# A ring of six raw weight places, and another order of work in the recurrent iterations

## The chip, the cores and the metric

The kernel runs on one core of a Trainium2 chip. The metric is the device time of one execution in microseconds (us), median of several runs.

## The reference, cut to what matters

A decoder trunk of two layers in float32 for 256 tokens of width 1024. The first layer's mixer is a gated DeltaNet, the second's a sparse attention; each layer ends with a SwiGLU block of hidden width 2816 and a small embedding product. The change touches the DeltaNet alone:

```
proj = rms_norm(h) @ w_in          # q, k, v: 4096 columns; z: 2048; beta, a: 32
q, k, v = silu(causal_conv4(proj[qkv]));  q, k L2-normed
for each of 16 heads, chunks of tokens:
    A = tril(beta * (k k^T) * decay, -1) + I
    u, w = A^-1 [beta v, beta k exp(gcum)]
    v_new = u - w S;  o = (q exp(gcum)) S + (q k^T * decay) v_new
    S = S exp(g_last) + (k decayed)^T v_new
o = rms_norm(o) * silu(z);  out = o @ w_out
```

## The kernel before, in words

Every engine has a program written out by hand, in order, with counting semaphores between them. Products of activations and weights are made from two halves of each number: the weights land raw in `w_raw` (`raw[:, q]`, two places of 128x2048 floats), ScalarE copies them to `w_hi` in a rounded format, VectorE writes the rest `raw - hi` to `w_lo`, and TensorE makes three products for each piece. One such 128x2048 piece is a unit. `hi_done` and `lo_done` count the splits, `unit_done` the units that TensorE has used. SyncE loads unit u when unit u-2 has been split (`lo_done`), into the same of two places.

The q, k, v stage has 16 units (0 to 15). In it TensorE makes unit u, while ScalarE and VectorE split the next and do the convolution of the last. GpSimd starts small transfers (`small_transfers`) when units 0 and 1 have landed.

Then come four recurrent iterations `delta(j)`, each for four heads and both chunks `c` of 128 tokens. An iteration has a head (products of keys `keys`, decay rows and columns `decay_rows`, `decay_cols`, whose exponentials ScalarE takes into `dA` and `dQ`), six levels v = 1 to 6 that build the inverse W of A block by block, and a tail with the state and the output. A level runs on TensorE as

```
y_products(v, 0); z_products(v - 1, 1); turned(v, 0); z_part(v - 1)
z_products(v, 0); y_products(v, 1); turned(v, 1)
```

The `y_products(v+1, 0)` that opens the next level waits for VectorE's `update(v, 0)`, which waits for `z_products(v, 0)`. VectorE's level is `y_out(v, 0)`, `update(v-1, 1)`, extra work, `update(v, 0)`, `y_out(v, 1)`. ScalarE's level is `w_packed(v, 0)`, the copy `turned(v, 0)`, `a_packed`, `w_packed(v, 1)`, the copy `turned(v, 1)`, extra work.

Between these lies the projection of z, the gate: iteration j makes units 2j and 2j+1 of the z stage in eight parts, `z_part(0)` to `z_part(7)`, six in the levels and two in the tail. A part needs one quarter (128x512) of a split unit. Before the change ScalarE splits unit 2j in the tail of the iteration before (four quarters in one place), and unit 2j+1 in its levels 1 to 3; VectorE does the rest of the quarter that ScalarE made in level v in its level v+1. Also between them lies the output of the previous iteration: `o_squares`, `o_root`, `o_scaled` and, in the tail, `o_turned` and the splits of it. The arrays of the iterations lie in `gdn`, which is empty in the q, k, v stage but for its end.

Lines of the profile: TensorE's `y_products` L680, `turned` and other transposes L448, `z_products` L698, `z_part` L469 to L471, `keys` L639, units of the q, k, v stage L453 to L455; VectorE's `update` L1640, `y_out` L1631, quarter L1654, `triangles` L1583, `o_scaled` L1723 and L1727; ScalarE's `turned` L1167, quarter L1163, `w_packed` L1172.

Of the kernel before, what the change touches and what calls it, by code (L numbers as in the profile page):

```python
# [44 lines left out]
QKV_BANKS = (1, 2, 3, 7)  # L45

# [10 lines left out]
def build(nc, x, p, mix_pre_norm, mix_post_norm, ffn_pre_norm, ffn_post_norm, gdn_w_in, gdn_conv_w, gdn_a_log,  # L57
          gdn_dt_bias, gdn_o_norm, gdn_w_out, kv_norm, kv_w, cmp_pos, cmp_w1, cmp_w2, nsa_w_qg, nsa_w_o,
          ffn_w_in, ffn_w_out, ple_w_in, ple_w_gate, out):
    with ExitStack() as ctx:  # L60
# [161 lines left out]
        landed = [sem("landed0"), sem("landed1")]  # L222
        S = {}
        for name in ("wt_act wt_dve hi_done lo_done hi_first lo_first unit_done x_in x_in1 w_first vec0_in vec_in small_in gain_in "
# [5 lines left out]
                     "y_ps y_sb t_ps t_sb ap_sb wp_sb zq_hi z_ps w_upd u_ps vn_sb fv_sb s_ps s_sb ks_ps r1_sb o_ps o_sb o_sq on_dve on_root on_rec ot_sb "  # L230
# [74 lines left out]
        def _(sp):  # L305
# [138 lines left out]
        def _(pe):  # L444
# [182 lines left out]

            def delta(j):

                def keys(c):  # L630
                    pe.wait_ge(S["silu_done"], 10 + 2 * j if j < 2 else 16)
                    if j == 0:
                        pe.wait_ge(S["conv_done"], 15)
                    else:
                        pe.wait_ge(S["vn_sb"], 2 * j)
                        pe.wait_ge(S["o_sb"], 2 * j)
# [6 lines left out]
                def decay_rows(c):  # L643
                    pe.wait_ge(S["gtri_done"], 2 * j + c + 1)
                    if c == 1 and j >= 2:
                        pe.wait_ge(S["olo_done"], 2 * j - 2)
                    for n in range(4):
                        last = mm(bank((4, 0)[c], 4, P)[:, n, :], gtri[:, c, n, :], tri_gt[:, :], start=True, stop=True)
                    last.then_inc(S["dA_ps"], 1)

                def decay_cols(c):
                    o = bank((5, 1)[c], 4, P)
                    mm(o, causb[:, :], over(identb[:, :], 1, 4), start=True, stop=False, skip_group_check=True)
                    mm(o, tri_gt[:, :], gtri[:, c], start=False, stop=True, skip_group_check=True).then_inc(S["dQ_ps"], 1)
# [65 lines left out]
                decay_cols(1)  # L720
                y_products(0, 0)
# [11 lines left out]
                for v in range(1, LV):  # L733
# [6 lines left out]
                    turned(v, 1)  # L740
                z_products(LV - 1, 1)
# [11 lines left out]
                for n in range(4):  # L753
# [7 lines left out]
                z_part(7)  # L761
# [250 lines left out]
        def _(act):  # L1012
# [9 lines left out]
            def split(stage, q, i=0):  # L1022
# [6 lines left out]
                A(whi[:, q, 0:n], raw[:, q, 0:n], ACT.Copy).then_inc(S["hi_done"], 1)  # L1029
# [117 lines left out]
            A(sm[6], balog[:, :, 0:HV], ACT.Exp, scale=-1.0).then_inc(S["ba_act"], 1)  # L1147
            taps(14)
            split("z", 0)
# [5 lines left out]
            def delta(j):  # L1155

                def quarter(u, part):
                    q = u % 2
                    if part == 0:
                        act.wait_ge(landed[q], 16 * (u - q) + 16 + 16 * q)  # L1160
                        act.wait_ge(S["unit_done"], u - 1)
                    c4 = slice(part * 512, (part + 1) * 512)
                    A(whi[:, q, c4], raw[:, q, c4], ACT.Copy).then_inc(S["hi_done" if part == 3 else "zq_hi"], 1)  # L1163
# [23 lines left out]
                for c in range(2):  # L1187
                    act.wait_ge(S["dA_ps"], 2 * j + c + 1)
                    A(dA[:, c], bank((4, 0)[c], 4, P), ACT.Exp).then_inc(S["dA_ex"], 1)
# [8 lines left out]
                for v in range(1, LV):  # L1198
# [6 lines left out]
                    if v == 1 and j:  # L1205
                        o_squares(1, j - 1)
                    if v <= 3:
                        quarter(U0["z"] + 2 * j + 1, v - 1)
                    if v == 3:
# [241 lines left out]
        def _(dve):  # L1451
# [3 lines left out]
            def split(stage, q, i=0):  # L1455
# [4 lines left out]
                V.tensor_tensor(wlo[:, q, 0:n], raw[:, q, 0:n], whi[:, q, 0:n], ALU.subtract).then_inc(S["lo_done"], 1)  # L1460
# [148 lines left out]
            split("z", 0)  # L1609
# [3 lines left out]
            def delta(j):  # L1613
# [33 lines left out]
                def quarter(u, part):  # L1647
                    q = u % 2
                    if part == 3:
                        dve.wait_ge(S["hi_done"], u + 1)  # L1650
                    else:
                        dve.wait_ge(S["zq_hi"], 3 * (u - U0["z"] - 1) + part + 1)
                    c4 = slice(part * 512, (part + 1) * 512)
                    last = V.tensor_tensor(wlo[:, q, c4], raw[:, q, c4], whi[:, q, c4], ALU.subtract)  # L1654
                    if part == 3:
                        last.then_inc(S["lo_done"], 1)

                keys_decayed(0)
                keys_decayed(1)
                scores_decayed(0)  # L1660
# [5 lines left out]
                for v in range(1, LV):  # L1666
# [4 lines left out]
                    if v == 1:  # L1671
# [360 lines left out]
```

## Time and profile before

| | |
|---|---|
| median of 3 runs (lowest to highest) | 1041.1 us (1041.1 to 1044.58) |
| the profiled execution | 1046.21 us |
| its span | 1044.2 us |
| busy: TensorE, VectorE, ScalarE | 971.8, 590.0, 523.9 us |
| mean granted TensorE clock | 0.981 of full speed |

The profile is that of one execution. A timeline row gives the start, the duration, the engine, the line, what is written and read, how many instructions were merged, and in brackets how long the engine had been idle and whom it waited for.

### The profile page before, as it was taken

What the parts mean: (1) busy time and instruction counts of PE and PEld (TensorE: products, weight loads), DVE (VectorE), ACT (ScalarE), POOL (GpSimd) and SP (SyncE); (2) the same over time, 40 slices, a digit from 0 to 9 for tenths busy, and PEclk for the clock granted to TensorE, in tenths of its full rate; (3) what the DMA queues carried; (4) which work ended last, traced back from release to release, by engine and by line L of the source; (5) the groups of instructions that cost most, each with busy time, mean ns of one, the idle gap of its engine ahead of it and who ended that gap; (6) DMA issues with size and microseconds to landing.
All of it is one profiled execution on the core that took longest, in us unless ns stands there. A gap on an engine that the chain in (4) does not pass through costs nothing.

```text
span 1044.2 us, 14423 instructions
## 1 busy us (share of the span) xinstructions
PE 971.8 (93%) x5405; PEld 807.2 (77%) x5405; DVE 590.0 (57%) x989; ACT 523.9 (50%) x912; POOL 23.1 (2%) x47
## 2 busy tenths in 40 slices
PE   6899998888888999999999899979999899999998
PEld 5788977777777877888888779966667688888876
DVE  4757874656555655555544677255663555554455
ACT  5555555565656445544443566135563644444353
POOL 6000000000000000000000000000000000000000
PEclk9899999999999999999999999977999899999999
DMA  7544412010101546777554645330002356555543
GB/s 236 183 152 144 139 41 68 17 64 18 65 21 63 178 155 207 237 222 240 191 191 151 207 142 161 99 129 0 1 1 81 111 175 197 184 178 182 181 161 121
DMA packets 105753, 138.27 MB, mean 132 GB/s; under 512 B 4569, under 2 KB 76514, under 8 KB 105698
## 3 DMA queue, kind: packets, MB, share of 16 engines
q1 hardware_dynamic: 103200, 130.04, 38.9%
q0 software_dynamic: 2160, 7.36, 2.1%
q8 instruction: 37, 0.61, 0.2%
q10 hardware_dynamic: 338, 0.12, 0.0%
q14 instruction: 18, 0.15, 0.0%
HBM read 136.45 MB, written 1.05 MB: 132 GB/s over the span
## 4 chain that ended last, share of the span: by engine, by line
PE 76%; DVE 10%; ACT 9%; issue 2%; DMA 2%; ACTq 0%; SPq 0%; DVEq 0%
PE ps L469 15%; PE ps L471 14%; PE ps L470 14%; PE ps L448 4%; DVE w_lo L1460 4%; PE ps L453 3%; ACT w_hi L1029 3%; PE ps L454 3%; PE ps L455 3%; PE ps L680 2%; PE ps L941 2%; PE ps L698 2%; PE ps L981 1%; PE ps L905 1%; PE ps L937 1%
## 5 line engine op out<-in xcount | busy, mean ns | idle before, releaser
L1460 DVE TENSOR_TENSOR w_lo<-w_raw,w_hi 128x2048 fp32r<-128x2048 f32 (+2 forms) x117 | 259.6, 2219 | 242.9 <-ACT w_hi L1029 242.8
L1029 ACT ACTIVATE w_hi<-w_raw 128x2048 fp32r<-128x2048 f32 (+2 forms) x117 | 216.9, 1854 | 256.3 <-PE ps L471 155.5
L469 PE MATMUL ps<-w_hi,x_hi 128*128 128x512 f32 x480 | 194.6, 405 | 13.3 <-DVE w_lo L1460 5.0
L471 PE MATMUL ps<-w_hi,x_lo 128*128 128x512 f32 x480 | 188.3, 392 | 0.0
L470 PE MATMUL ps<-w_lo,x_hi 128*128 128x512 f32 x480 | 188.0, 392 | 0.0
L469 PEld LDWEIGHTS ps<-w_hi,x_hi 128*128 128x128 f32 x480 | 90.7, 189 | 36.4 <-DVE w_lo L1460 10.0
L471 PEld LDWEIGHTS ps<-w_hi,x_lo 128*128 128x128 f32 x480 | 90.6, 189 | 19.8
L470 PEld LDWEIGHTS ps<-w_lo,x_hi 128*128 128x128 f32 x480 | 90.9, 189 | 16.7
L453 PE MATMUL ps<-x_hi,w_hi 128*128 128x256 f32 x320 | 93.2, 291 | 4.0 <-DVE w_lo L1460 3.7
L454 PE MATMUL ps<-x_lo,w_hi 128*128 128x256 f32 x320 | 91.7, 287 | 0.0
L455 PE MATMUL ps<-x_hi,w_lo 128*128 128x256 f32 x320 | 91.6, 286 | 0.0
L469 PE MATMUL ps<-w_hi,big 128*128 128x512 f32 x224 | 88.2, 394 | 2.2 <-DVE w_lo L1460 1.3
L471 PE MATMUL ps<-w_hi,big 128*128 128x512 f32 x224 | 87.3, 390 | 0.0
L470 PE MATMUL ps<-w_lo,big 128*128 128x512 f32 x224 | 87.2, 389 | 0.0
L453 PEld LDWEIGHTS ps<-x_hi,w_hi 128*128 128x128 f32 x320 | 62.7, 196 | 7.3 <-DVE w_lo L1460 3.9
L448 PE MATMUL ps<-ident,scr 128*128 128x128 f32 x296 | 50.7, 290 | 15.0 <-ACT scr L1172 9.1
L454 PEld LDWEIGHTS ps<-x_lo,w_hi 128*128 128x128 f32 x320 | 62.6, 196 | 0.0
L455 PEld LDWEIGHTS ps<-x_hi,w_lo 128*128 128x128 f32 x320 | 62.6, 196 | 0.0
L448 PEld LDWEIGHTS ps<-ident,scr 128*128 128x128 f32 x296 | 37.6, 149 | 21.5 <-ACT scr L1172 12.2
L469 PEld LDWEIGHTS ps<-w_hi,big 128*128 128x128 f32 x224 | 42.0, 188 | 12.7 <-DVE w_lo L1460 2.9
L1285 ACT ACTIVATE scr<-ps,rstd_col 128x256 f32<-128x256 f32 x44 | 20.6, 473 | 58.3 <-PE ps L471 58.3
L471 PEld LDWEIGHTS ps<-w_hi,big 128*128 128x128 f32 x224 | 42.0, 188 | 8.9
(308 smaller groups left out, 1491.2 us busy)
## 6 DMA issues: line engine op xcount, KB each, us to landing
w_raw<-in_ffn_w_in SPq DMA_DIRECT2D x88, 512.0 KB, 4.7
w_raw<-in_gdn_w_in SPq DMA_DIRECT2D x48, 512.0 KB, 4.8
w_raw<-in_ffn_w_out SPq DMA_DIRECT2D x40, 512.0 KB, 3.9
w_raw<-in_gdn_w_out SPq DMA_DIRECT2D x16, 512.0 KB, 4.5
w_raw<-in_ple_w_gate SPq DMA_DIRECT2D x16, 512.0 KB, 4.6
w_raw<-in_kv_w SPq DMA_DIRECT2D x12, 512.0 KB, 4.5
qkvT<-in_cmp_w POOLq DMA_DIRECT2D x8, 512.0 KB, 5.4
w_raw<-in_nsa_w_qg SPq DMA_DIRECT2D x8, 512.0 KB, 4.4
```

Of the source, the lines that this page charges most:

```text
L448: return nc.tensor.transpose(o, i, ident[:, :])
L453: mm(o, whi[:, q, col:col + P], xh(k), start=start, stop=False, skip_group_check=True)
L454: mm(o, whi[:, q, col:col + P], xl(k), start=False, stop=False, skip_group_check=True)
L455: return mm(o, wlo[:, q, col:col + P], xh(k), start=False, stop=stop, skip_group_check=True)
L469: mm(o, hi, w_h, start=first and kk == 0, stop=False, skip_group_check=True)
L470: mm(o, hi, w_l, start=False, stop=False, skip_group_check=True)
L471: return mm(o, lo, w_h, start=False, stop=end and kk == n - 1, skip_group_check=True)
L680: last = mm(bank((4, 0)[c], 2, P)[:, n, :], a_, r, start=True, stop=True)
L698: last = mm(bank(2 + c, 2, P)[:, n, :], TTp[:, c, n, :] if v else even0[:, :], yb[:, c, n, :], start=True, stop=True)
L941: mm(s1[:, b, :], qf[half, r // 2, P:T], kf[half, b, :], start=b == 0, stop=False, skip_group_check=True)
L1029: A(whi[:, q, 0:n], raw[:, q, 0:n], ACT.Copy).then_inc(S["hi_done"], 1)
L1460: V.tensor_tensor(wlo[:, q, 0:n], raw[:, q, 0:n], whi[:, q, 0:n], ALU.subtract).then_inc(S["lo_done"], 1)
```

## The change

The raw weights of the q, k, v stage get a ring of six places: the two old ones and four in `gdn[0:8192]`. SyncE asks for units 1 to 5 at once, and for unit u when unit u-6+1 has been counted as split. The small transfers wait for unit 3 as well.

In the iterations, ScalarE and VectorE split the z units a quarter at a time, and only quarter 0 of the next iteration is split in the tail. ScalarE makes quarter m = 8j + 1 in level 1, 2 in level 2, 3 and 4 in level 3, 5 in level 5, 6 and 7 in level 6. VectorE makes the rest of quarter v in level v, ahead of `update(v, 0)`; 6 after `y_out(6, 1)`; 7 in the tail. `z_part(6)` moves ahead of `z_products(6, 1)`. The decay rows of the next iteration, and their exponentials, move into the tail; the head begins without a wait for the output; the tail's output product is cut in two (first the part of the state, then that of `vn`); `o_squares(1)` moves from level 1 to the tail, `qdec` from level 1 to level 4; the scaled values `bv` are made from PSUM ahead of the copy `vn`. At the end of the last iteration the first unit of the output projection is split after the first output.

```diff
@@ -261,6 +264,14 @@
             j, n = divmod(head, 4)
             return 2 * j + n if n < 2 else HK + 2 * j + n - 2
+
+        def ring_raw(u):
+
+            s = u % RING
+            return raw[:, s, :] if s < 2 else gdn[:, 2048 * (s - 2):2048 * (s - 1)]
+
+        def ring_count(u):
+            return 32 * (u // RING) + (16 if u % RING == 0 else 32)
         block = ctx.enter_context(nc.Block())
...
             sp.dma_start(first[:, 4:8, :], source("qkv", 0, 0)[:, 4:8, :]).then_inc(landed[0], 16)
-            load("qkv", 0, 1)
-            for u in range(2, 2 * PAIRS["qkv"]):
-                sp.wait_ge(S["lo_done"], u - 1)
-                load("qkv", u // 2, u % 2)
+            for u in range(1, 2 * PAIRS["qkv"]):
+                if u >= RING:
+                    sp.wait_ge(S["lo_done"], u - RING + 1)
+                dst, src = ring_raw(u).rearrange("p (k n) -> p k n", n=UW), source("qkv", u // 2, u % 2)
+                for part in (slice(0, 4), slice(4, 8)):
+                    sp.dma_start(dst[:, part, :], src[:, part, :]).then_inc(ring[u % RING], 16)
             def stream(stage):
                 for u in range(2 * PAIRS[stage]):
...
+                pool.wait_ge(ring[3], 32)
                 pool.dma_start(wba[:, :, :], win[:, :, 6144:6176]).then_inc(S["small_in"], 16)
...
+            def decay_rows(j, c):
+
+                pe.wait_ge(S["gtri_done"], 2 * j + c + 1)
+                if c == 0 and j >= 2:
+                    pe.wait_ge(S["olo_done"], 2 * j - 2)
+                for n in range(4):
+                    last = mm(bank((0, 4)[c], 4, P)[:, n, :], gtri[:, c, n, :], tri_gt[:, :], start=True, stop=True)
+                last.then_inc(S["dA_ps"], 1)
+
             def delta(j):
...
                 def y_products(v, c):
                     if v == 0:
+                        pe.wait_ge(S["dA_ex"], 2 * j + 2)
                         pe.wait_ge(S["a_sb"], 2 * j + c + 1)
                     else:
...
                 def z_part(part):
                     q, kk = divmod(part, 4)
-                    if kk == 0:
+                    if kk < 3:
+                        pe.wait_ge(S["zq_lo"], 3 * (2 * j + q) + kk + 1)
+                    else:
...
@@ -710,14 +730,13 @@
                     if kk == 3:
                         last.then_inc(S["unit_done"], 1)
+                if j == 0:
+                    decay_rows(0, 0)
+                    decay_rows(0, 1)
                 keys(0)
-                decay_rows(0)
-                keys(1)
-                decay_rows(1)
-                if j >= 2:
-                    pe.wait_ge(S["olo_done"], 2 * j - 3)
                 decay_cols(0)
...
                     turned(v, 1)
+                z_part(6)
                 z_products(LV - 1, 1)
...
                 last.then_inc(S["s_ps"], 1)
-                for n in range(4):
-                    last = mm(bank(1, 4, P)[:, n, :], dQ[:, 0, n, :], vn[:, 0, n, :], start=True, stop=True)
-                last.then_inc(S["o_ps"], 1)
-                z_part(6)
+                z_part(7)
+                pe.wait_ge(S["vn_sb"], 2 * j + 1)
                 pe.wait_ge(S["s_sb"], j + 1)
                 for n in range(4):
                     last = mm(bank(4, 4, P)[:, n, :], qkvT[:, HK + 2 * j + n // 2, P:T], Ss[:, n, :], start=True, stop=True)
                 last.then_inc(S["ks_ps"], 1)
-                z_part(7)
+                for n in range(4):
+                    last = mm(bank(1, 4, P)[:, n, :], dQ[:, 0, n, :], vn[:, 0, n, :], start=True, stop=True)
+                last.then_inc(S["o_ps"], 1)
+                if j < 3:
+                    decay_rows(j + 1, 0)
                 pe.wait_ge(S["r1_sb"], j + 1)
                 pe.wait_ge(S["w_upd"], 14 * j + 14)
                 for n in range(4):
                     last = mm(bank(2, 4, P)[:, n, :], W[:, 1, n, :], bv[:, 1, n, :], start=True, stop=True)
                 last.then_inc(S["u_ps"], 1)
-                pe.wait_ge(S["vn_sb"], 2 * j + 2)
                 pe.wait_ge(S["qdec_sb"], j + 1)
                 for n in range(4):
-                    mm(bank(3, 4, P)[:, n, :], eq[:, n, :], Ss[:, n, :], start=True, stop=False)
-                    last = mm(bank(3, 4, P)[:, n, :], dQ[:, 1, n, :], vn[:, 1, n, :], start=False, stop=True)
+                    mm(bank(3, 4, P)[:, n, :], eq[:, n, :], Ss[:, n, :], start=n == 0, stop=False, skip_group_check=True)
+                if j < 3:
+                    decay_rows(j + 1, 1)
+                pe.wait_ge(S["vn_sb"], 2 * j + 2)
+                for n in range(4):
+                    last = mm(bank(3, 4, P)[:, n, :], dQ[:, 1, n, :], vn[:, 1, n, :], start=False, stop=n == 3,
+                              skip_group_check=True)
                 last.then_inc(S["o_ps"], 1)
...
-                act.wait_ge(landed[q], i * 32 + (16 * U0[stage] + 16 + 16 * q))
+                if stage == "qkv":
+                    act.wait_ge(ring[u % RING], ring_count(u))
+                else:
+                    act.wait_ge(landed[q], i * 32 + (16 * U0[stage] + 16 + 16 * q - RING_OFF))
...
+            def z_quarter(m):
+                if m < 32:
+                    quarter(U0["z"] + m // 4, m % 4)
+
             taps(14)
-            split("z", 0)
+            z_quarter(0)
...
-                        quarter(U0["z"] + 2 * j + 1, 3)
                     if v == 4 and j:
                         act.wait_ge(S["on_dve"], j)
                         A(ost[:, 1], ost[:, 1], ACT.Sqrt).then_inc(S["on_root"], 1)
+                    for m in ((), (1,), (2,), (3, 4), (), (5,), (6, 7))[v]:
+                        z_quarter(8 * j + m)
                 if j:
                     o_split_hi_part(j - 1, (5, 0))
                 act.wait_ge(S["s_ps"], j + 1)
                 A(Ss, bank(2, 4, P), ACT.Copy).then_inc(S["s_sb"], 1)
-                for part in range(4):
-                    quarter(U0["z"] + 2 * j + 2, part)
-                o_out(0, j)
-                o_squares(0, j)
                 if j == 0:
                     for u in (13, 14, 15):
                         silu_qkv(u)
@@ -1227,11 +1252,25 @@
                 act.wait_ge(S["unit_done"], U0["z"] + 2 * j + 2)
                 for a in range(TT):
                     A(zs[:, a], bank(6 + a, 4, P), ACT.Silu).then_inc(S["zs_sb"], 1)
-                o_out(1, j)
                 if j < 3:
                     table(ACT.Exp)
+                o_out(0, j)
+                z_quarter(8 * j + 8)
+                if j < 3:
+                    decay_a(j + 1, 0)
+                o_squares(0, j)
+                if j < 3:
+                    decay_a(j + 1, 1)
                 else:
-                    o_squares(1, 3)
+                    for part in range(4):
+                        quarter(U0["gout"], part)
+                o_out(1, j)
+                o_squares(1, j)
+
+            def decay_a(j, c):
+
...
@@ -1668,30 +1711,29 @@
                     if v == 1:
                         values_scaled(1)
                     update(v - 1, 1)
-                    if v == 1:
+                    if v < 6:
+                        z_quarter(8 * j + v)
+                    if v in (2, 3) and j < 3:
+                        triangles(j + 1, v - 2)
+                    if v == 3 and j:
+                        o_root(j - 1)
+                    if v == 4:
                         dve.wait_ge(S["eq_ex"], j + 1)
                         e4 = eq.rearrange("p (k r) s -> p k r s", r=2)
                         V.tensor_tensor(e4, over(qkvT[:, 2 * j:2 * j + 2, P:T], 2, 2), e4, ALU.mult).then_inc(S["qdec_sb"], 1)
-                    if v in (2, 3):
-                        quarter(U0["z"] + 2 * j + 1, v - 2)
-                        if j < 3:
-                            triangles(j + 1, v - 2)
-                    if v == 4:
-                        quarter(U0["z"] + 2 * j + 1, 2)
-                        quarter(U0["z"] + 2 * j + 1, 3)
-                    if v == 3 and j:
-                        o_root(j - 1)
                     if v >= 5 and j:
                         o_scaled(j - 1, v - 5)
                     update(v, 0)
                     y_out(v, 1)
...
                 update(LV - 1, 1)
...
                 if j == 0:
                     dve.wait_ge(S["cum_act"], 2)
-                V.tensor_tensor(bv[:, 0], vn[:, 0], over(faft[:, 0, 4 * j:4 * j + 4], 2, P), ALU.mult).then_inc(S["fv_sb"], 1)
+                V.tensor_tensor(bv[:, 0], bank(4, 4, P), over(faft[:, 0, 4 * j:4 * j + 4], 2, P), ALU.mult).then_inc(S["fv_sb"], 1)
+                V.tensor_copy(vn[:, 0], bank(4, 4, P)).then_inc(S["vn_sb"], 1)
+                z_quarter(8 * j + 7)
                 if j:
                     o_split_lo_part(j - 1, (5, 0))
                 dve.wait_ge(S["ks_ps"], j + 1)
@@ -1704,8 +1746,11 @@
                 last.then_inc(S["r1_sb"], 1)
                 dve.wait_ge(S["u_ps"], 2 * j + 2)
                 V.tensor_copy(vn[:, 1], bank(2, 4, P)).then_inc(S["vn_sb"], 1)
-                for part in range(4):
-                    quarter(U0["z"] + 2 * j + 2, part)
+                if j < 3:
+                    z_quarter(8 * j + 8)
+                else:
+                    for part in range(4):
+                        quarter(U0["gout"], part)
             def o_root(j):
```

## Rows read from the trace of the kernel before

**Rows 1.** The page: its head, and busy time by engine.
```profile
span 1044.2 us, 14423 instructions
PE 971.8 (93%) x5405; PEld 807.2 (77%) x5405; DVE 590.0 (57%) x989; ACT 523.9 (50%) x912; POOL 23.1 (2%) x47
```
**Rows 2.** The chain that ended last, around unit 2: start, duration, what.
```profile
16.37 9.43 DMA w_raw<-in_gdn_w_in
...
30.18 0.58 PE ps L453
```
**Rows 3.** Busy time by stretch: stretch and length, engines' busy time (instructions), granted clock, DMA share, GB/s.
```profile
12.00:13.00 1.00, 1.00 (x6) 1.00 (x5) 0.63 (x3) 1.00 (x2) 0.33 (x2) 1.00 0.00 0
...
26.30:30.10 3.80, 0.18 (x2) 0.00 (x0) 2.27 (x2) 2.16 (x3) 0.00 (x0) 0.81 0.89 309
30.10:35.50 5.40, 5.32 (x25) 5.32 (x26) 3.67 (x8) 3.22 (x5) 0.00 (x0) 0.50 0.66 211
35.50:38.40 2.90, 2.90 (x25) 2.80 (x24) 2.90 (x7) 0.57 (x1) 0.00 (x0) 1.00 0.20 30
```
**Rows 4.** TensorE's waits, 130 to 335 us: who for whom, total, times, longest.
```profile
PE ps L448 <- ACT scr L1172: 9.1, 10, 1.2
```
**Rows 5.** Timeline of TensorE from level 3 to level 4 of iteration 1.
```profile
203.49 0.38 PE L448 MATMUL ps<-ident,scr 128*128 128x128 f32 x2
203.72 0.71 PE L680 MATMUL ps<-gdn,scr 128*128 128x128 f32 x4
204.44 0.68 PE L698 MATMUL ps<-gdn 128*128 128x128 f32 x4
205.68 0.44 PE L448 MATMUL ps<-ident,scr 128*128 128x128 f32 x2 [0.56 <-ACT scr L1172]
```
**Rows 6.** Timeline of ScalarE in iteration 1.
```profile
195.70 0.62 ACT L1163 ACTIVATE w_hi<-w_raw 128x512 fp32r<-128x512 f32 x1
...
203.91 0.38 ACT L1167 ACTIVATE gdn<-ps 128x256 f32<-128x256 f32 x1 [1.29 <-PE ps L448]
204.19 1.14 ACT L1163 ACTIVATE w_hi<-w_raw 128x512 fp32r<-128x512 f32 x2
```
**Rows 7.** Timeline of VectorE, levels 2 to 5 of iteration 1.
```profile
196.35 0.69 DVE L1654 TENSOR_TENSOR w_lo<-w_raw,w_hi 128x512 fp32r<-128x512 f32 x1 [0.43 <-ACT w_hi L1163]
...
201.26 0.68 DVE L1654 TENSOR_TENSOR w_lo<-w_raw,w_hi 128x512 fp32r<-128x512 f32 x1
201.86 0.68 DVE L1583 TENSOR_TENSOR gdn<-small,tri_le 128x512 f32<-128x512 f32 x1
...
203.24 0.42 DVE L1640 TENSOR_TENSOR gdn<-gdn,ps 128x256 f32<-128x256 f32 x1 [0.56 <-PE ps L698]
...
210.60 0.20 DVE L1723 RECIPROCAL o_stats<-o_stats 128x8 f32<-128x8 f32 x1 [0.27 <-ACT o_stats L1213]
210.84 1.14 DVE L1727 SCALAR_TENSOR_TENSOR gdn<-gdn,o_stats 128x128 f32<-128x128 f32 x4
```
**Rows 8.** Timeline of TensorE, level 6 of iteration 1 to level 1 of iteration 2.
```profile
217.46 0.38 PE L448 MATMUL ps<-ident,scr 128*128 128x128 f32 x2
218.41 0.68 PE L698 MATMUL ps<-gdn 128*128 128x128 f32 x4 [0.57 <-ACT gdn L1167]
218.93 1.06 PE L745 MATMUL ps<-gdn 128*128 128x128 f32 x8
...
231.81 0.46 PE L639 MATMUL ps<-qkvT 128*128 128x128 f32 x2 [0.78 <-ACT gdn L1241]
...
241.77 0.69 PE L680 MATMUL ps<-gdn,scr 128*128 128x128 f32 x4 [0.46 <-ACT scr L1180]
```
**Rows 9.** Timeline: VectorE before the first iteration, TensorE after the last, and at 384 us.
```profile
132.06 2.28 DVE L1460 TENSOR_TENSOR w_lo<-w_raw,w_hi 128x2048 fp32r<-128x2048 f32 x1
...
335.83 0.47 PE L469 MATMUL ps<-w_hi,o_split 128*128 128x512 f32 x1 [0.40 <-issue]
...
384.38 0.47 PE L469 MATMUL ps<-w_hi,x_hi 128*128 128x512 f32 x1 [1.81 <-DVE x_lo L1480]
```

More of the change, by code:

```diff
@@ L45 @@
 QKV_BANKS = (1, 2, 3, 7)
+RING = 6
+RING_OFF = 160
 def unit_width(stage, u):
@@ L222, in build @@
         landed = [sem("landed0"), sem("landed1")]
+        ring = landed + [sem(f"ring{i}") for i in range(2, RING)]
         S = {}
@@ L626, in _ @@
             mm(bank(6, 2, 32)[:, 1, :], tri_gt[:, :], gflat, start=True, stop=True).then_inc(S["cum_ps"], 1)
+            def decay_rows(j, c):
[5 more added lines that the diff above has]
+                last.then_inc(S["dA_ps"], 1)
             def delta(j):
                 def keys(c):
-                    pe.wait_ge(S["silu_done"], 10 + 2 * j if j < 2 else 16)
+                    if j < 2 and c == 0:
+                        pe.wait_ge(S["silu_done"], 10 if j == 0 else 16)
                     if j == 0:
                         pe.wait_ge(S["conv_done"], 15)
-                    else:
-                        pe.wait_ge(S["vn_sb"], 2 * j)
+                    elif c == 1:
                         pe.wait_ge(S["o_sb"], 2 * j)
@@ L641, in keys @@
                     last.then_inc(S["kq_ps"], 1)
[L643 to L646, printed above, removed]
-                    for n in range(4):
-                        last = mm(bank((4, 0)[c], 4, P)[:, n, :], gtri[:, c, n, :], tri_gt[:, :], start=True, stop=True)
-                    last.then_inc(S["dA_ps"], 1)
                 def decay_cols(c):
+                    if c == 1 and j:
+                        pe.wait_ge(S["o_sb"], 2 * j - 1)
                     o = bank((5, 1)[c], 4, P)
@@ L711, in z_part @@
                         last.then_inc(S["unit_done"], 1)
+                if j == 0:
+                    decay_rows(0, 0)
+                    decay_rows(0, 1)
                 keys(0)
-                decay_rows(0)
-                keys(1)
-                decay_rows(1)
-                if j >= 2:
-                    pe.wait_ge(S["olo_done"], 2 * j - 3)
                 decay_cols(0)
                 decay_cols(1)
+                keys(1)
                 y_products(0, 0)
@@ L1025, in split @@
                 n = unit_width(stage, i * 2 + q) if isinstance(i, int) else 4 * NW
[L1026 removed]
+                if stage == "qkv":
+                    act.wait_ge(ring[u % RING], ring_count(u))
+                else:
+                    act.wait_ge(landed[q], i * 32 + (16 * U0[stage] + 16 + 16 * q - RING_OFF))
                 if not isinstance(u, int) or u >= 2:
                     act.wait_ge(S["unit_done"], u - 1)
[L1029 removed]
+                A(whi[:, q, 0:n], ring_raw(u) if stage == "qkv" else raw[:, q, 0:n], ACT.Copy).then_inc(S["hi_done"], 1)
             act.wait_ge(S["cst_dve"], 1)
@@ L1147, in _, with quarter @@
             A(sm[6], balog[:, :, 0:HV], ACT.Exp, scale=-1.0).then_inc(S["ba_act"], 1)
+            def quarter(u, part):
+                q = u % 2
+                if part == 0:
+                    act.wait_ge(landed[q], 16 * (u - q) + 16 + 16 * q - RING_OFF)
+                    act.wait_ge(S["unit_done"], u - 1)
+                c4 = slice(part * 512, (part + 1) * 512)
+                A(whi[:, q, c4], raw[:, q, c4], ACT.Copy).then_inc(S["hi_done" if part == 3 else "zq_hi"], 1)
+            def z_quarter(m):
+                if m < 32:
+                    quarter(U0["z"] + m // 4, m % 4)
             taps(14)
-            split("z", 0)
+            z_quarter(0)
             taps(15)
@@ L1155, in delta @@
             def delta(j):
[L1157 to L1163, printed above, removed]
                 def turned(v, c):
@@ L1186, in delta @@
                     A(even(W[:, c], 1), even(over(ident[:, :], 1, 4), 1), ACT.Copy).then_inc(S["w_init"], 1)
-                for c in range(2):
-                    act.wait_ge(S["dA_ps"], 2 * j + c + 1)
-                    A(dA[:, c], bank((4, 0)[c], 4, P), ACT.Exp).then_inc(S["dA_ex"], 1)
+                if j == 0:
+                    decay_a(0, 0)
+                    decay_a(0, 1)
                 for c in range(2):
@@ L1204, in delta @@
                     turned(v, 1)
[L1205 to L1209, printed above, removed]
-                        quarter(U0["z"] + 2 * j + 1, 3)
                     if v == 4 and j:
@@ L1459, in split @@
                 dve.wait_ge(S["hi_done"], u + 1)
-                V.tensor_tensor(wlo[:, q, 0:n], raw[:, q, 0:n], whi[:, q, 0:n], ALU.subtract).then_inc(S["lo_done"], 1)
+                V.tensor_tensor(wlo[:, q, 0:n], ring_raw(u) if stage == "qkv" else raw[:, q, 0:n], whi[:, q, 0:n],
+                                ALU.subtract).then_inc(S["lo_done"], 1)
             for t, v in ((rows, 0.0), (ident[:, :], 0.0), (epsc[:, 0:1], EPS), (epsc[:, 1:2], 1.0), (ones[:, :], 1.0),
@@ L1608, in _, with quarter, z_quarter @@
             conv(15)
-            split("z", 0)
+            def quarter(u, part):
+                q = u % 2
+                if part == 3:
+                    dve.wait_ge(S["hi_done"], u + 1)
+                else:
+                    dve.wait_ge(S["zq_hi"], 3 * (u - U0["z"]) + part + 1)
+                c4 = slice(part * 512, (part + 1) * 512)
+                V.tensor_tensor(wlo[:, q, c4], raw[:, q, c4], whi[:, q, c4],
+                                ALU.subtract).then_inc(S["lo_done" if part == 3 else "zq_lo"], 1)
+            def z_quarter(m):
+                if m < 32:
+                    quarter(U0["z"] + m // 4, m % 4)
+            z_quarter(0)
             dve.wait_ge(S["cum_act"], 2)
@@ L1645, in values_scaled @@
                                     ALU.mult).then_inc(S["bv_sb"], 1)
[L1647 to L1656, printed above, removed]
                 keys_decayed(0)
+                scores_decayed(0)
                 keys_decayed(1)
-                scores_decayed(0)
                 y_out(0, 0)
```

10 lines of the change are left out of this document (6 added, 4 removed).

## The prediction, made before the changed kernel was run

> **What bounds the kernel now.** I read the page first, then the busy time by stretches of 25 us, then the chain and the waits of the two stages that the change touches, and last the timelines of one iteration, engine by engine. The page says that TensorE is busy 971.8 of 1044.2 us [rows 1]; no TensorE product is removed by the change (the decay rows and the output product are only moved and cut), so what can be gained is waiting time of TensorE and time at a low clock. In the q, k, v stage there is one place with both. The chain shows unit 2's load taking 9.43 us from its issue at 16.37, and its products only at 30.18 [rows 2]. The stretches show TensorE all but idle from 26.3 to 30.1, then at a granted clock of 0.50 (its level of 1.2 GHz) until 35.5 [rows 3]. In the iterations (about 129 to 335 us) TensorE waits little: most for ScalarE's `w_packed` (10 waits, 9.1 us; [rows 4]), the rest are small, some 25 us in all of about 206. One iteration lasts 52.2 us, the distance of two `keys` rows (179.6 to 231.8; [rows 8] has the second).
>
> **The ring: a gain of 6.1 us.** Before, unit 2 isn't asked for until unit 0 is split, and the DMA engines stand idle at 12 to 13 us [rows 3]. With the ring it is asked for at once. Unit 1 is in by 12 us, when the engines fall idle; at 309 GB/s [rows 3] the 1.05 MB of unit 2 follow it by 3.4 us, so by 15.5. Its split (1.9 us on ScalarE, 2.3 on VectorE) needs unit 0's products to be done, at about 20.4, and ends by 25 us, ahead of the end of unit 1 at 26.4. So 3.8 us of idling go [rows 3]. Unit 2 then starts at full clock: 25 products took 5.3 us at 0.50 and take 2.9 to 3.0 at 1.00 [rows 3], another 2.3. Later units were not held by loads. The small transfers start perhaps 1 us later, and are needed by ScalarE only some 20 us on: nothing.
>
> **The new order in a level: a loss of 37 us.** This is the largest term, and it is the order of the quarters. VectorE now makes the rest of quarter v in its level v, ahead of `update(v, 0)`. ScalarE makes the other half of the same quarter in its own level v, but behind its copy `turned(v, 1)`. That copy needs TensorE's `turned(v, 1)`, which comes after `z_products(v, 0)` and `y_products(v, 1)`. So VectorE, which works in order, stands at the quarter with `update(v, 0)` queued behind it, although its input is long there; and TensorE's next instruction, `y_products(v + 1, 0)`, waits for exactly that update. Before, VectorE made the quarter of the level before, and took it early [rows 7].
> Level 3 to 4 of iteration 1 gives the price. Count from t = 0 at 203.72, where `y_products(4, 0)` starts now without a wait [rows 5]. ScalarE's copy starts at 0.19 and the quarter at 0.47 [rows 6]; a single quarter takes 0.62, so it ends at 1.09. VectorE takes up such a result 0.03 later (196.35 after 195.70 + 0.62) [rows 6, 7], and its quarter keeps it for 0.60 (201.26 to 201.86) [rows 7]: 1.72. The update takes 0.42 and TensorE starts 0.06 after one (203.24 + 0.42, and 203.72) [rows 5, 7]: 2.20. That is the wait at level 1. At level 2 and 3 `triangles` stands between the quarter and the update, 0.60 more (201.86 to 202.46) [rows 7]: 2.80. At level 5, from iteration 1 on, the reciprocal and `o_scaled` stand there, 0.24 + 1.1 more [rows 7]: 3.54. Level 4 has no such wait, for its quarter was made by ScalarE in level 3. The last iteration has no `triangles`.
> Nothing behind the wait can make it up: `y_products(v + 1, 0)` (0.72) and `z_products(v, 1)` (0.73) follow it, then `turned` [rows 5], and VectorE and ScalarE have finished their part by then. What it does take in is the old wait for `w_packed`. Now `turned(4, 0)` starts 1.96 after t = 0, without a wait it would be 1.45 [rows 5]: 0.51 of level 3's 2.80 was there already, and 1.2 at level 1 in iterations 1 to 3, where `o_squares` also stood before it (the longest such wait, [rows 4]). Sums: iteration 0, 2.20 + 2.80 + 2.29 + 2.20 = 9.5; iterations 1 and 2, 1.0 + 2.80 + 2.29 + 3.54 = 9.6 each; iteration 3, 1.0 + 2.20 + 1.7 + 3.54 = 8.4. Together 37.1 us.
> The skill speaks to this too: the Trainium skill, page "TensorE: Matmul & The Clock Gate", section "Architectural detail: the array is 16× 32×32, not 1× 128×128", says that ScalarE and VectorE take their queues strictly first in, first out. By that no later update can slip past the quarter and the loss is the full 37 us; if VectorE could pass it, it would be near nothing. The trace agrees: no row of VectorE there is out of program order.
>
> **The tail and the head: a gain of 3.7 us, less 0.9.** Level 6 ends with the same kind of wait, now of `z_part(6)` itself: 0.47 + 0.62 + 0.03 + 0.68 + 0.06 = 1.86 after t = 0 (217.69), then 1.48 for the part and 0.52 for `z_products(6, 1)`: `L745` starts at 3.86, now at 1.24 [rows 8]. From L745 to the next level 1 it is 22.84 now (218.93 to 241.77) [rows 8]. By the new order I count, with the same durations: L745 and the turned output 1.84 (the direct `bv` saves 0.6), L751 0.99, a short wait for quarter 7 and `z_part(7)` to 4.51, L759 and L754 to 6.14, decay rows 0.89, L765 0.99, the state's part 0.95, decay rows 0.89, the rest 0.89: `keys` at 10.75. Then keys, two pairs of columns, keys: `y_products(0, 0)` at 14.7, and level 1 at 18.9, as now 4.17 on. ScalarE's tail (Ss, a table, two silus, a table, output, quarter, decay, squares, decay, output, squares) is at the output at 11.5 and needed at 13.8: covered, with 2 us to spare. So 3.86 + 18.89 = 22.75 against 24.08: 1.3 us less in each of two boundaries. After iteration 0, ScalarE has three more silus, and 1.0 is left. Together 3.7. After the last iteration the quarters of the output projection come behind the first output: its first product at 14.7 after t = 0 against 13.7 now (322.1 to 335.83) [rows 9], a loss of 0.9. Before the first iteration VectorE splits a quarter in place of a unit of 2.28 [rows 9], 1.6 less, of which TensorE gets 0.8, for the decay rows and columns then bound.
>
> **The clock: a loss of 7 us.** TensorE now idles up to 3.5 us. The rows show a fall to 0.50 after idling 3.7 us [rows 2, 3], and none after waits of up to 1.81 us that stand among products (384.38) [rows 9]. The 3.5 us of level 5, in iterations 1 to 3, are near the first; the 2.2 to 2.8 us lie between. I take three falls, each at 2.4 us (the 5.3 us for products that take 2.9, [rows 3]). Bounds: none, 0; one at each of the 16 waits, 38 us.
>
> **Sum.** -6.1 - 0.8 + 37.1 - 3.7 + 0.9 + 7.2 = +34.6 us: a span of 1079 and, with the 2 us around it, a profiled run of 1081. The profiled run before, 1046.2, is 5.1 over the median; I put the difference on the median: 1041.1 + 34.6 = 1076 us.
>
> **Rivals.**
> (a) The forecast, the waits with a few falls of the clock: 0.40, its own range 1070 to 1083.
> (b) The waits without falls: 1041.1 + 27.4 = 1068. For it: all the iterations ran at 1.00 before, and 4.2 us of products follow each wait. 0.22.
> (c) The clock falls at half the waits or more, since waits of 2.2 to 3.5 us come each 6.5 us: eight falls give 1088, sixteen 1107. 0.22. Beside it stands a rule of the Trainium skill, page "TensorE: Matmul & The Clock Gate", section "HAM oscillation — how this bites in real kernels": bursts of products with waits between them start each burst cold. By that rule the time is that of this case; whether the waits here are long enough no row of before settles.
> (d) The other side: VectorE's wait for the same level's quarter is hidden. Then only gains are left: -6.1 - 0.8 - 3.7 + 0.9 and the 1.2 at three levels 1, -13.3 us, 1028. It decides at 13.3 / 16 = 0.8 us a wait: below it the change gains. Against it: the update ends 0.06 us before TensorE needs it now [rows 5, 7], so there is no slack to hide in. 0.06.
> (e) The ring's loads share the DMA engines with unit 1 in place of following it: the 6 us are not gained, and up to 6 more are lost, 1082 to 1088. For it: the engines are full until 11 us; against it: one queue, asked in order. 0.06.
> (f) Part of the waits is hidden, and it comes out within 0.5%: 0.04.
>
> Half a per cent, 5 us, is about what a measurement here can tell from no change. Slower by more: 0.91; within: 0.03; faster: 0.06. The range of 8 in 10 leaves out (d), (f), and the far end of (c): 1062 to 1100.
>
> **What would show it.** In the profile after: TensorE's L680 waiting for VectorE's update (L1640 before), twelve to sixteen times, 2.2 to 3.5 us, some 40 us in all, where that wait doesn't exist now; VectorE waiting for ScalarE's quarter as often; no wait for `w_packed` at level 1; one iteration of 58 to 63 us in place of 52.2; unit 2 at about 26.4 us with the clock at 1.00; and a clock row that counts the falls. The prediction is wrong if those waits are under 0.8 us, or if the granted clock is below 0.8 in all of the iterations.

## The result, and the profile after

The changed kernel takes 1081.86 us (median of 4 runs, 1078.34 to 1084.89), the kernel before 1042.53 us in the same session: ratio 1.037, 95% interval 1.0335 to 1.040. It is slower by 39.3 us; the forecast was slower by 34.6, 1076 us. Times and ratios in this document are those of fast runs; one run, of 1095.5 us, was a slow one and is left out of them.

The page of the changed kernel: span, and busy time by engine.
```profile
span 1082.8 us, 14430 instructions
...
PE 981.6 (91%) x5405; PEld 819.2 (76%) x5405; DVE 588.6 (54%) x992; ACT 524.4 (48%) x915; POOL 23.1 (2%) x47
```
Only TensorE's busy time grew by more than 0.5 us, and its 9.8 us more are the same 5405 products, longer at a lower clock [against rows 1]. So the 38.6 us of the span are waiting and clock. Marks that both traces have cut the span in four (the cumulative sums after the last q, k, v unit, 127.09 and 120.80; `y_products(1, 0)` of iteration 0, 139.82 and 134.81; the first product of the output projection, 335.83 and 376.66; the end):

| stretch | before | after | change | forecast |
|---|---|---|---|---|
| start to the end of q, k, v | 127.1 | 120.8 | -6.3 | -6.1 |
| first head | 12.7 | 14.0 | +1.3 | -0.8 |
| iterations, to the output projection | 196.0 | 241.9 | +45.8 | +34.3 and 7.2 of clock |
| rest | 708.4 | 706.1 | -2.2 | 0 |

TensorE's waits, 100 to 400 us, in the changed kernel (L698 is `y_products`, L1694 VectorE's update, L483 `z_part`, L1657 VectorE's quarter, L462 `turned`):
```profile
PE ps L698 <- DVE gdn L1694: 40.7, 16, 3.3
PE ps L483 <- DVE w_lo L1657: 6.9, 4, 1.7
PE ps L462 <- ACT scr L1205: 3.2, 3, 1.1
...
PE ps L771 <- DVE gdn L1734: 0.8, 1, 0.8
PE ps L787 <- DVE gdn L1744: 0.3, 1, 0.3
```
The first row has no match before the change. The wait for `w_packed` fell from 10 times and 9.1 us [rows 4] to 3 times and 3.2. The whole mechanism stands in level 1 of iteration 1. TensorE:
```profile
197.82 0.38 PE L462 MATMUL ps<-ident,scr 128*128 128x128 f32 x2
200.25 0.71 PE L698 MATMUL ps<-gdn,scr 128*128 128x128 f32 x4 [2.05 <-DVE gdn L1694]
200.80 0.61 PE L716 MATMUL ps<-gdn 128*128 128x128 f32 x4
201.25 0.38 PE L462 MATMUL ps<-ident,scr 128*128 128x128 f32 x2
```
ScalarE:
```profile
198.24 0.38 ACT L1200 ACTIVATE gdn<-ps 128x256 f32<-128x256 f32 x1 [2.06 <-PE ps L462]
198.52 0.62 ACT L1183 ACTIVATE w_hi<-w_raw 128x512 fp32r<-128x512 f32 x1
```
VectorE:
```profile
199.17 0.69 DVE L1657 TENSOR_TENSOR w_lo<-w_raw,w_hi 128x512 fp32r<-128x512 f32 x1 [3.52 <-ACT w_hi L1183]
199.78 0.41 DVE L1694 TENSOR_TENSOR gdn<-gdn,ps 128x256 f32<-128x256 f32 x1
```
Read down: TensorE's transpose ends, ScalarE copies it (198.24) and only then splits the quarter (198.52); VectorE had stood idle for 3.52 us for it, does its half (199.17) and then the update (199.78), and TensorE goes on at 200.25. The update itself needed nothing later than 197.8.

Busy time by stretch, from one `y_products(1, 0)` to the next, the last to the output projection; the columns as in [rows 3].
```profile
134.81:193.57 58.76, 44.99 (x293) 38.77 (x293) 25.80 (x58) 29.22 (x74) 0.00 (x0) 0.97 0.11 36
193.57:258.45 64.88, 50.24 (x300) 43.52 (x301) 29.56 (x71) 30.72 (x76) 0.00 (x0) 0.89 0.10 33
258.45:321.66 63.21, 48.56 (x301) 41.91 (x301) 29.57 (x71) 30.74 (x76) 0.00 (x0) 0.92 0.11 34
321.66:376.66 55.00, 40.02 (x236) 34.77 (x237) 24.99 (x58) 25.61 (x63) 0.00 (x0) 0.91 0.11 39
```
Before, these took 49.75, 52.2, 52.2 and 41.9 us at 1.00. The granted clock is the second part of the loss: a mean of 0.92 over 241.8 us is some 38 us at the low level of 0.50.

### The profile page after: what moved, and what is told of

It reads as the page before. It is cut to its first block, busy times and chain, and to the rows that moved or that the text cites. A ratio compares the mean times of both kernels' runs of the same rounds, so it can differ in the third digit from the quotient of the medians.

```text
span 1082.8 us, 14430 instructions
## 1 busy us (share of the span) xinstructions
PE 981.6 (91%) x5405; PEld 819.2 (76%) x5405; DVE 588.6 (54%) x992; ACT 524.4 (48%) x915; POOL 23.1 (2%) x47
## 3 DMA queue, kind: packets, MB, share of 16 engines
HBM read 136.45 MB, written 1.05 MB: 127 GB/s over the span
## 4 chain that ended last, share of the span: by engine, by line
PE 76%; DVE 10%; ACT 8%; issue 3%; DMA 2%; ACTq 0%; SPq 0%; DVEq 0%
PE ps L483 15%; PE ps L484 14%; PE ps L485 14%; PE ps L462 4%; PE ps L467 4%; DVE w_lo L1499 4%; PE ps L469 3%; PE ps L468 3%; PE ps L698 3%; ACT w_hi L1058 3%; PE ps L716 2%; PE ps L967 2%; PE ps L1007 1%; PE ps L931 1%; ACT w_hi L1183 1%
## 5 line engine op out<-in xcount | busy, mean ns | idle before, releaser
L1499 DVE TENSOR_TENSOR w_lo<-w_raw,w_hi 128x2048 fp32r<-128x2048 f32 (+2 forms) x106 | 234.4, 2211 | 215.3 <-ACT w_hi L1058 215.1
L1058 ACT ACTIVATE w_hi<-w_raw 128x2048 fp32r<-128x2048 f32 (+2 forms) x106 | 195.9, 1848 | 218.3 <-PE ps L485 152.9
L483 PE MATMUL ps<-w_hi,x_hi 128*128 128x512 f32 x480 | 197.9, 412 | 20.0 <-DVE w_lo L1657 6.9
L484 PE MATMUL ps<-w_lo,x_hi 128*128 128x512 f32 x480 | 190.4, 397 | 0.0
L483 PEld LDWEIGHTS ps<-w_hi,x_hi 128*128 128x128 f32 x480 | 92.8, 193 | 45.2 <-DVE w_lo L1499 9.6
L483 PE MATMUL ps<-w_hi,big 128*128 128x512 f32 x224 | 88.2, 394 | 2.2 <-DVE w_lo L1499 1.3
L698 PE MATMUL ps<-gdn,scr 128*128 128x128 f32 x192 | 35.9, 315 | 42.5 <-DVE gdn L1694 40.7
L698 PEld LDWEIGHTS ps<-gdn,scr 128*128 128x128 f32 x192 | 28.8, 214 | 47.5 <-DVE gdn L1694 47.1
L462 PE MATMUL ps<-ident,scr 128*128 128x128 f32 x296 | 52.3, 296 | 8.9 <-ACT scr L1129 4.8
L1657 DVE TENSOR_TENSOR w_lo<-w_raw,w_hi 128x512 fp32r<-128x512 f32 x36 | 24.5, 688 | 65.6 <-ACT w_hi L1183 65.6
L1200 ACT ACTIVATE gdn<-ps 128x256 f32<-128x256 f32 x48 | 18.4, 383 | 76.2 <-PE ps L462 76.2
```

The costliest lines, as they stand in the source:

```text
L462: return nc.tensor.transpose(o, i, ident[:, :])
L483: mm(o, hi, w_h, start=first and kk == 0, stop=False, skip_group_check=True)
L484: mm(o, hi, w_l, start=False, stop=False, skip_group_check=True)
L698: last = mm(bank((4, 0)[c], 2, P)[:, n, :], a_, r, start=True, stop=True)
L1058: A(whi[:, q, 0:n], ring_raw(u) if stage == "qkv" else raw[:, q, 0:n], ACT.Copy).then_inc(S["hi_done"], 1)
L1499: V.tensor_tensor(wlo[:, q, 0:n], ring_raw(u) if stage == "qkv" else raw[:, q, 0:n], whi[:, q, 0:n], ALU.subtract).then_inc(S["lo_done"], 1)
```

## The experiments

Ratios are to the kernel before, run in the same session.

| run | us | ratio (95%) |
|---|---|---|
| the change | 1081.9 | 1.037 (1.0335 to 1.040) |
| ScalarE a quarter ahead | 1035.2 | 0.990 (0.987 to 0.994) |
| VectorE's quarter last | 1040.1 | 0.996 (0.994 to 0.998) |
| ring without early loads | 1080.6 | 1.034 (1.031 to 1.037) |
| ring alone | 1038.4 | 0.993 (0.991 to 0.996) |
| products in the waits | 1068.6 | 1.024 (1.021 to 1.027) |
| small transfers later alone | 1040.4 | 0.996 (0.995 to 0.998) |
| a quarter ahead, quarter 6 early | 1029.1 | 0.985 (0.982 to 0.988) |
| late quarter on the kernel before | 1082.0 | 1.038 (1.033 to 1.044) |
| the fastest, without early loads | 1026.5 | 0.984 (0.981 to 0.987) |

**ScalarE a quarter ahead.** On the changed kernel:
```diff
             z_quarter(0)
+            z_quarter(1)
...
-                    for m in ((), (1,), (2,), (3, 4), (), (5,), (6, 7))[v]:
+                    for m in (v + 1,):
...
                 z_quarter(8 * j + 8)
+                z_quarter(8 * j + 9)
```


> The changed kernel, but ScalarE makes quarter v + 1 in level v (before: quarter v), and two quarters ahead of each iteration in place of one; VectorE's and TensorE's programs are untouched. My theory: the 16 waits of TensorE for VectorE's update (40.7 us in the changed kernel) stand behind quarters that ScalarE makes too late. Then they vanish, the four waits for z_part(6) (6.9 us) too, and with them the falls of the clock: 1020 to 1028 us, below the kernel before. Rival 1, the tail and head in their new order are what costs: the waits move there and the time stays above 1060. Rival 2, VectorE simply has too much work ahead of its update: the time falls by under 10 us.

1035.2 us: 46.7 less than the change with not one instruction taken away, and faster than before, but 7 us above my range. TensorE's waits in it:
```profile
PE ps L462 <- ACT scr L1206: 4.7, 3, 1.6
PE ps L483 <- DVE w_lo L1659: 3.6, 4, 0.9
```
No wait for the update is left, so both rivals fall. The range was too low for three reasons. I had taken off the wait for `z_part(6)` whole, and 0.9 of 1.7 us stayed, four times: VectorE does `y_out(6, 1)` first. ScalarE's quarter in level 4 comes on top of the square root's table, 1.6 in place of 1.1, three times. And the clock was to stay up, but its mean is 0.97 and 0.96 over the last two iterations of this trace (232.9 to 283.8, and on to 330), which is some 3 us of work (an estimate from these two rows).

**VectorE's quarter last.**
```diff
                     update(v - 1, 1)
-                    if v < 6:
-                        z_quarter(8 * j + v)
...
                     y_out(v, 1)
-                    if v == 6:
-                        z_quarter(8 * j + 6)
+                    z_quarter(8 * j + v)
```


> The changed kernel, but VectorE makes its quarter at the end of the level, behind update(v, 0) and y_out(v, 1), in place of ahead of them; ScalarE and TensorE untouched. My theory: only the place of the waiting quarter ahead of the update matters, so the 16 waits for the update go to near 0; z_part may wait 0.2 us a level for the later quarter, and the four waits of 1.7 us for z_part(6) stay: 1028 to 1037 us. Rival (the quarter's own lateness holds TensorE anyway, through z_part): above 1055.

1040.1 us, 3 above the range, and far from the rival. The late quarter stays late here; it only no longer stands in front of the update:
```profile
PE ps L483 <- DVE w_lo L1657: 6.9, 4, 1.7
PE ps L462 <- ACT scr L1205: 5.4, 7, 1.1
```
The four waits for `z_part(6)` are untouched, as expected. So of the change's loss, moving one instruction of VectorE in each level behind the update and `y_out` takes back 41.8 us.

**The ring without early loads.**
```diff
-                if u >= RING:
-                    sp.wait_ge(S["lo_done"], u - RING + 1)
+                if u >= 2:
+                    sp.wait_ge(S["lo_done"], u - 1)
```


> The changed kernel with all six places, but SyncE asks for unit u only when unit u - 2 is split, as before the change. My theory: the ring's gain is the wait for unit 2 and the low clock behind it, so 6 us are lost again: 1085 to 1090 us, with TensorE idle for 3.7 us before unit 2. Rival (the ring gains nothing, the start gains by something else): no change.

My theory of the start falls: 1080.6 us, nothing is lost. Unit 2 is asked for as late as before (at 15.93; before, at 15.96), but ScalarE's split of it starts at 21.16, not 25.82:
```profile
21.16 1.91 ACT L1058 ACTIVATE w_hi<-gdn 128x2048 fp32r<-128x2048 f32 x1 [1.98 <-DMA gdn<-in_gdn_w_in]
```
and GpSimd's queue tells why. Its first small transfer in this kernel:
```profile
26.84 1.04 POOL L401 DMA_DIRECT2D gdn<-in_gdn_w_in  x1 [14.40 <-DMA gdn<-in_gdn_w_in]
```
and in the kernel before, with the last of them:
```profile
13.09 1.04 POOL L387 DMA_DIRECT2D gdn<-in_gdn_w_in  x1 [0.69 <-DMA w_raw<-in_gdn_w_in]
...
20.20 0.55 POOL L397 DMA_DIRECT2D post_gains<-in_ffn_post_norm  x1
```
Before, 2.11 MB of small transfers were issued just as unit 2's load was, and unit 2 took 9.43 us [rows 2]; without them it takes about 5. The change moved them behind unit 3, which put them 6 us later (19.14 in place of 13.09; here, with the late loads, 26.84). I had written "perhaps 1 us later" and costed that edit at nothing.

**The ring alone** on the kernel before (places, loads and the small transfers' wait).

> The kernel before with the ring of six places alone (loads, split addresses, the small transfers' wait), iterations untouched. My theory: 6 us faster than before, 1035 to 1037 us. Rival (the early loads disturb unit 1 or the small transfers): within 2 us of before.

1038.4 us, 5 faster, 1.4 above my range. It doesn't tell the ring from the small transfers' wait, which the next does.

**Small transfers later alone**, on the kernel before, two raw places:
```diff
-                pool.wait_ge(landed[1], 32)
+                pool.wait_ge(landed[1], 64)
```


> The kernel before with one edit: GpSimd's small transfers wait until unit 3 has landed, in place of unit 1. Two raw places, no ring. The run without early loads lost nothing, so the ring's gain may be this wait alone: the small transfers no longer run beside unit 2's load (5 us in place of 9.4). This theory: 5 to 6 us faster than before, 1036 to 1039, as with the ring alone. Rival, the first reading (the ring's early request is needed): within 1 us of before.

The count of 64 stands for unit 3, that of 32 for unit 1. 1040.4 us, 3.5 faster, 1.4 above my range, and more than the rival allows. In its trace the q, k, v stage ends at 121.1 (127.1 before, 120.7 with the ring alone), with no wait of TensorE from unit 1 on, and the output projection starts at 329.9 (335.8 before, 329.5 with the ring alone). By the traces one constant does what six places do, but for 0.4 us. The medians by themselves say less: the two ratios lie 0.003 apart, 3 us, and their intervals (0.991 to 0.996, 0.995 to 0.998) would leave the ring anything from nothing to some 6 us. Nor do they show the whole 6.0 us that the trace gains up to the output projection; where the rest goes behind it wasn't followed.

**Products in the waits.**
```diff
+                        if c == 0:
+                            for n in range({2: 8, 3: 11, 4: 11, 6: 14 if j else 8}.get(v, 0)):
+                                mm(bank(4, 4, P), causb[:, :], over(identb[:, :], 1, 4), start=True, stop=True)
                         pe.wait_ge(S["w_upd"], 14 * j + 2 * (v - 1) + c + 1)
```


> The changed kernel with products of no use put into TensorE's program ahead of each of the 16 waits for update(v, 0) (8 to 14 products of 128x512 in bf16, 1.7 to 3.0 us by the 0.21 us of such a row, into a bank that is written anew behind them). They add no result. It measures the clock by itself. My theory: of the 39 us lost, 27 to 30 are waits and the rest is the low clock behind them, so with the waits filled the clock stays at 1.00 in the iterations, the waits shrink by what fills them, and the time falls to 1066 to 1073 us. Rival (the low clock costs nothing, since the chain behind the waits isn't bound by products): no change or slower, 1080 or more.

1068.6 us, as expected: more products, less time. Its iterations, and the wait for the update:
```profile
120.00:365.00 245.00, 221.04 (x1402) 174.52 (x1401) 125.37 (x297) 127.37 (x307) 0.00 (x0) 1.00 0.12 40
```
```profile
PE ps L701 <- DVE gdn L1697: 4.5, 14, 0.4
```
The clock is at 1.00 throughout. So the low clock costs 13.3 us of the median (1081.86 - 1068.58). That is rather too little, for two waits of the last iteration (2.05 and 2.19 us) are filled with some 2.4 us of products. With the clock out of the way the iterations take 225.3 us (132.84 to 358.18): 29.3 more than before are waits and order alone. In the two profiled runs the clock then has 16.5 of the iterations' 45.8 us, and 1.6 in the head before them (14.0 us against 12.4).

**The late quarter on the kernel before.**
```diff
-                    if v in (2, 3):
-                        quarter(U0["z"] + 2 * j + 1, v - 2)
-                        if j < 3:
-                            triangles(j + 1, v - 2)
-                    if v == 4:
-                        quarter(U0["z"] + 2 * j + 1, 2)
+                    if v <= 3:
+                        quarter(U0["z"] + 2 * j + 1, v - 1)
+                    if v == 3:
                         quarter(U0["z"] + 2 * j + 1, 3)
+                    if v in (2, 3) and j < 3:
+                        triangles(j + 1, v - 2)
```


> The kernel before with one edit, in VectorE's program alone: the quarters of unit 2j + 1 are made in the level in which ScalarE makes them, ahead of update(v, 0) (levels 1, 2, and two at 3), in place of a level later. Nothing else of the change. My theory: this order alone makes the loss, so TensorE waits for the update at levels 1 to 3, 12 times, 2.05, 2.65 and some 3.2 us. Of these come off the old waits (1.2 at level 1, 0.5 at level 3) and 0.45 each for the two product groups behind, which run closer: 5 us an iteration, 20 in all, and 4 to 8 of low clock: 1066 to 1073 us. Rival (the other moves are needed to make it slow): within 5 us of before.

1082.0 us (1078.8 to 1090.7), 9 above my range. The profiled run took 1095.5, more than those three. It has the twelve waits; those at level 1 of the last three iterations are 3.2 us, where I had 2.05:
```profile
PE ps L680 <- DVE gdn L1640: 34.5, 12, 3.4
```
and the clock in it fell:
```profile
139.80:193.00 53.20, 40.94 (x252) 35.92 (x251) 20.64 (x45) 24.70 (x58) 0.00 (x0) 0.90 0.11 32
193.00:250.00 57.00, 44.48 (x255) 37.76 (x253) 26.70 (x66) 25.15 (x65) 0.00 (x0) 0.88 0.08 27
```
The new waits, less 5.9 us of the old wait for `w_packed` (9.1 [rows 4], now 3.2) and 0.45 us for each of the twelve, are 23 us, where I had 20. The clock took more than the 4 to 8 us that I gave it. The three faster runs show that too: their mean granted clock is 0.961 to 0.973 against 0.980 to 0.988 of the kernel before, which comes to at most some 18 us (an estimate: the mean shortfall from 1.00 times the span, less that of the kernel before). So four instructions of VectorE in each iteration, a level too early, make the kernel before as slow as the whole change.

**The fastest versions.** ScalarE a quarter ahead, and VectorE's quarter 6 ahead of `update(6, 0)`:
```diff
+                    if v == 6:
+                        z_quarter(8 * j + 6)
                     update(v, 0)
                     y_out(v, 1)
-                    if v == 6:
-                        z_quarter(8 * j + 6)
```


> The kernel with ScalarE a quarter ahead (1035 us), and VectorE's quarter 6 made ahead of update(6, 0), where VectorE stands idle, in place of behind y_out(6, 1). The four waits of 0.9 us for z_part(6) should vanish: 1031 to 1032 us. Rival (the wait moves to z_products(6, 1), which needs ScalarE's copy): no change.

1029.1 us, 1.5% under the kernel before and 2 us under my range, so the rival falls. No wait for a quarter is left in levels and tail; the longest in total there are
```profile
PE ps L462 <- ACT scr L1206: 4.7, 3, 1.6
PE ps L483 <- DVE gdn L1700: 2.2, 4, 0.5
```
And the same with the loads no earlier than before the change:

> The fastest version (a quarter ahead, quarter 6 early, 1029 us) with SyncE's waits as before the change, so that no unit is loaded more than two ahead. My theory: the start gains by the later small transfers alone, so no change: 1027 to 1031 us. Rival (the ring is worth 2 to 6 us): 1031 to 1035.

1026.5 us, half a us under my range. The early loads are worth nothing here too.

## Why the prediction was right, and where its steps were off

**The order of the quarters** was the cause. The sixteen waits are there, at 2.05 to 2.19, 2.65, 2.8 and 3.34 us where I had worked out 2.20, 2.80, 2.80 and 3.54 up to the start of the next product (0.15 to 0.2 of that is the end of the product before). Taking the order out of the change takes back 42 to 47 us; putting it into the kernel before costs some 39.

**That 1076 came within 6 us of 1082 is partly luck**: the waits were put 5 us too high and the clock 6 to 9 us too low, and the two errors stand against each other.

**The size of the waits** was too high. Tail and quarters together were forecast at +34.3 and are +29.3 with the clock held. The step that failed is "nothing behind the wait can make it up": I counted 0.72 and 0.73 for `y_products(v + 1, 0)` and `z_products(v, 1)` (the row gives 0.68 for the second [rows 5]), and behind a wait they take 0.55 and 0.45 from start to start (200.25 to 201.25 above). Before, `z_products(3, 1)` started at 204.44 [rows 5], just behind ScalarE's copy `turned(3, 1)` that it needs (203.91 + 0.38 [rows 6]); behind a wait that copy is long there. The timeline shows no idle time for such a short wait. Sixteen times 0.45 is 7.2 us, 2.2 more than the 5; of these 0.7 are the tail of iteration 0 (below), and the rest wasn't followed.

**The clock** was too small a term: 7.2 forecast, 13.3 measured by the medians and 16.5 in the iterations of the two profiled runs. I had let it fall only where TensorE idles 3.5 us, in three places. Of the sixteen waits eight have products at the low level right behind them, one of these in part: one of the seven shortest (2.05 and 2.19 us), two of the four of 2.65, both of 2.8, and the three of 3.34. Two waits of 2.65 us, from level 2 of iterations 1 and 2:
```profile
206.79 1.22 PE L698 MATMUL ps<-gdn,scr 128*128 128x128 f32 x4 [2.65 <-DVE gdn L1694]
```
```profile
271.69 0.71 PE L698 MATMUL ps<-gdn,scr 128*128 128x128 f32 x4 [2.65 <-DVE gdn L1694]
```
The same four products take 1.22 us in the one and 0.71 in the other. And with the late quarter on the kernel before, four of the six waits of 3.2 to 3.4 us have no fall behind them. What decides, the traces don't settle. So rival (c) had the number of falls right, eight at half the waits; its 1088 is too high since its waits are, and since a fall costs some 2.1 us (16.5 / 8) and not 2.4. For the same reason an iteration took 64.9 and 63.2 us where I had put 58 to 63. The premise that no wait up to 1.81 us has a fall behind it was a reading of one row (384.38 [rows 9]); the same trace has another, of 1.82 us, behind which a product of 0.47 us takes 0.76:
```profile
814.35 0.76 PE L469 MATMUL ps<-w_hi,x_hi 128*128 128x512 f32 x1 [1.82 <-DVE x_lo L1480]
```

**The tail** was right: from `z_part(6)` to the next `y_products(1, 0)` I had counted 20.9 us, and it takes 21.0 (237.41 to 258.45) in the two later boundaries; after iteration 0 it takes 21.9, 0.7 more than counted there, with VectorE late twice (L771 and L698, 0.8 us each). The versions with the quarters in time show what the new order is worth: an iteration of 48.1 us in the fastest against 52.2.

**The start** was right in size, -6.3 for -6.1, and wrong in cause. The step that failed is "unit 2 isn't asked for until unit 0 is split": that was true and cost nothing, and the term put at nothing, the later small transfers, was the whole gain. The 9.43 us were the small transfers beside the load. That the size came out is luck.

**The first head** was to gain 0.8 and lost 1.3: the decay rows now go first and wait 1.64 us for `triangles`, right behind small products, and the stretch from 120.8 to 134.8 ran at 0.88. Five more versions with this head ran at 0.88 there, the fastest too. With the waits filled further on, the same head took 12.4 us at 1.00, though nothing was put into this wait; why the clock stayed up there isn't known. The 2.2 us gained in the rest stand beside the fall of the clock at 814 us before, which has no match after it; no edit touches that place.

## What to carry to other kernels

When two engines share the halves of one piece of work, look where each half stands in its engine's order, not how long it takes: an instruction placed ahead of a critical one must have all its inputs a stage earlier, or it hands its wait to everything behind it. Idle slots hold work only if the input is there when the slot opens. Before more buffers are given to a late load, look at what else was issued beside it: here a constant in another queue did the work of four buffers. And a wait of TensorE can cost more than its length, since the clock may fall behind it.

## What the runs showed of the hardware

The granted clock fell behind eight of sixteen waits of 2.05 to 3.34 us with some 4 us of products and more between them, in some cases and not in others of the same length. It fell behind a wait of 1.64 us in six versions and not in a seventh, and in the kernel before behind one of 1.82 us. With the sixteen waits filled by 1.7 to 3.0 us of products of no use it stayed at 1.00 over 245 us, and the kernel was 13.3 us faster. Some 2.1 MB of small transfers from GpSimd's queue made a load of 1.05 MB from SyncE's take 9.4 us in place of about 5.
